# Seven block products in place of eight for the projections of attention heads 2 to 7

### Which function is being tuned?

```python
def _chunk_attention(q, k, v, q_g, k_g, rel_bias):      # CHUNK 64, ATT_LEFT_CHUNKS 8, T 512
    ...
    q = _rms(q, q_g).reshape(B, N, CHUNK, H, dh)
    k = _rms(k, k_g).reshape(B, N, CHUNK, H, dh)
    ...
    scores = jnp.einsum('bnqhd,bnkhd->bnhqk', q, kb).astype(jnp.float32) * (dh ** -0.5)
    ...
    bias_idx = jnp.clip(dist, -MAX_REL, MAX_REL) + MAX_REL
    bias = rel_bias.astype(jnp.float32)[:, bias_idx]
    ...
    scores = jnp.where(valid[None, :, None, None, :], scores + bias[None, None], -jnp.inf)
    p = jax.nn.softmax(scores, axis=-1).astype(v.dtype)
    out = jnp.einsum('bnhqk,bnkhd->bnqhd', p, vb)
    return out.reshape(B, T, H * dh)

def second_block(x, c, norm_g, w_ada, b_ada, w_in, q_norm_g, k_norm_g, rel_bias, ...):
    ...
        h = _rms(x, norm_g[l]) * (1.0 + scale[:, None, :]) + shift[:, None, :]
        proj = h @ w_in[l]                              # 512 x 2048 by 2048 x 8192
        a_q, a_k, a_v, a_z, g_q, g_f, g_i, g_z = jnp.split(proj, offsets, axis=-1)
        hs = (B, T, ATT_HEADS, ATT_HEAD_DIM)            # 8 heads of 128
        att = _chunk_attention(a_q.reshape(hs), a_k.reshape(hs), a_v.reshape(hs), ...)
        att = att * jax.nn.silu(a_z)
        hg = _hgrn2(g_q, g_f, g_i, lbs[l], hg_norm_g[l]) * jax.nn.silu(g_z)
        y = jnp.concatenate([att, hg], axis=-1) @ w_out[l]
        x = x + gate[:, None, :] * y
```

### Which lines change?

Heads 0 and 1 stay as they were. In heads 2 to 7, query and key form one pair of tiles, value and gate another. A pair is a product of a 2 x 2 matrix of weight blocks (two tiles by two halves of the 2048 features) and a 2 x 2 matrix of activation blocks (halves of features by halves of tokens), computed as seven block products of 8 slices, each slice three matmuls of 256 columns. VectorE forms the four sums of weight blocks of each pair (128x1024), and the low parts of all seven blocks; ScalarE rounds the seven high parts. ScalarE copies two products of a pair from PSUM to SBUF, VectorE reads five with an addition or subtraction of 256 columns. Four sums or differences of activation blocks are formed once, mostly during head 1, and split as well; the high and the low part of one quarter of the activations are saved to DRAM ahead of it, and come back for the next stage (`hg`), whose first projection takes its slices in another order. The transposes of a head's values and weights, the weighing of the values and the gate move to the following head's first pair (head 7's into the first projection of `hg`). The outputs of heads 0 to 6 go to DRAM and come back later. All eight heads are written out, without a loop. A scaled activation is kept in place in `Y`, no longer in a ring of buffers.

```diff
@@ -47,6 +47,9 @@
 NATT = 8
 NHG = 8
 
+NPLAIN = 2
+NPAIR = 2 * (NATT - NPLAIN)
...
+        SPLIT_AT = (1, 2, 3, 5, 6, 7, 4)
+        PAIR_FROM = (raw_block(0, 0), block_sums[0], block_sums[1], raw_block(0, 1), block_sums[0], block_sums[1],
+                     raw_block(1, 1))
+        PAIR_FIRST = (ps_s[:, 0, 0:TOKENS], ps_t[:, 0, 0:TOKENS])
+        PAIR_SECOND, PAIR_LONG = ps_p[:, slot("fast", 0), 0:TOKENS], ps_p[:, slot("fast", 1), 0:TOKENS]
+        PAIR_OUT = ((qkv2[:, 0, :], qkv2[:, 1, :]), (qkv2[:, 2, :], wk[:, 3, :]))
+        EARLY_K, LATE_K = slice(0, HALF_K), slice(HALF_K, KT)
+        def pair_no(i, v):
+            return 2 * (i - NPLAIN) + v
...
+            def save_late():
+                sp.wait_ge(moving_hi, 1 + 3 * KT)
+                sp.dma_start(block_spill[0], act_hi[:, EARLY_K, LATE_TOKENS].bitcast(F32)).then_inc(s_saved[0], 16)
+                sp.wait_ge(moving, 1 + 3 * KT)
+                sp.dma_start(block_spill[1], act_lo[:, EARLY_K, LATE_TOKENS].bitcast(F32)).then_inc(s_saved[1], 16)
...
+            pair_hi = (
+                lambda k: act_hi[:, k, EARLY_TOKENS], lambda k: T_SHORT[:, k, :] if k < 4 else T_LONG[:, k - 4, :],
+                lambda k: T_MID[:, k, :], lambda k: act_hi[:, HALF_K + k, EARLY_TOKENS],
+                lambda k: act_hi[:, k, LATE_TOKENS], lambda k: act_hi[:, HALF_K + k, LATE_TOKENS],
+                lambda k: act_lo[:, k, LATE_TOKENS])
+            pair_lo = (
+                act_lo[:, EARLY_K, EARLY_TOKENS], y_lows[:, EARLY_K, EARLY_TOKENS], y_lows[:, LATE_K, LATE_TOKENS],
+                act_lo[:, LATE_K, EARLY_TOKENS], y_lows[:, EARLY_K, LATE_TOKENS], act_lo[:, LATE_K, LATE_TOKENS],
+                y_lows[:, LATE_K, EARLY_TOKENS])
+            def pair_product(q, n, hooks=None):
+                i, v = q // 2 + NPLAIN, q % 2
+                pe.wait_ge(block_split.sem, block_split.at("pair", q, SPLIT_AT[n]))
+                if q == 0 and n in (1, 2, 4, 6):
+                    pe.wait_ge(token_split, {1: 2, 2: 3, 4: 4, 6: 5}[n])
+                if n == 0:
+                    if v == 0:
+                        pe.wait_ge(scores_free.sem, scores_free.at("att", i - 1, 3))
+                    else:
+                        pe.wait_ge(probsT_ready.sem, probsT_ready.at("att", i - 1, 3))
+                        pe.wait_ge(probs_low.sem, probs_low.at("att", i - 1, 3))
+                elif n in (1, 2) and q:
+                    pe.wait_ge(bank_read.sem, bank_read.at("pair", q - 1, 3 + n))
+                elif n in (1, 2):
+                    w = slot("fast", n - 1)
+                    pe.wait_ge(evac[w], half("att", NPLAIN - 1, 2 + (n - 1)) + 2)
+                elif n == 3:
+                    pe.wait_ge(corner_copied.sem, corner_copied.at("pair", q, 1))
+                else:
+                    pe.wait_ge(bank_read.sem, bank_read.at("pair", q, (2, 1, 3)[n - 4]))
+                wh, wl = fast_slot(n, w_hi), fast_slot(n, w_lo)
+                o = (PAIR_FIRST[v], PAIR_SECOND, PAIR_LONG, PAIR_FIRST[v], PAIR_LONG, PAIR_SECOND, PAIR_LONG)[n]
+                for k in range(HALF_K):
+                    c, hi, lo = slice(k * P, (k + 1) * P), pair_hi[n](k), pair_lo[n][:, k, :]
+                    mm(o, wh[:, c], hi, start=n < 3 and k == 0, stop=False, skip_group_check=True)
+                    mm(o, wh[:, c], lo, start=False, stop=False, skip_group_check=True)
+                    last = mm(o, wl[:, c], hi, start=False, stop=k == HALF_K - 1, skip_group_check=True)
+                    if k == HALF_K - 1:
+                        last.then_inc(product_done.sem, 1)
+                    if hooks and k in hooks:
+                        hooks[k]()
...
+            def att_pairs(i):
+                v = qkv2[:, 2, :]
+                keys, values = pair_no(i, 0), pair_no(i, 1)
...
+                def score(t):
+                    scores("att", i, t, qk2_hi, qk2_lo, (qkv2, tp2))
+                pair_product(keys, 0)
+                if i > NPLAIN:
+                    turn_value("att", i - 1, 2, v, QT)
+                pair_product(keys, 1)
+                if i > NPLAIN:
+                    turn_head(i - 1, (0, 1))
+                pair_product(keys, 2)
+                if i > NPLAIN:
+                    turn_head(i - 1, (2, 3))
+                pair_product(keys, 3)
+                pair_product(keys, 4)
+                if i > NPLAIN:
+                    weigh_head(i - 1)
+                pair_product(keys, 5)
+                pair_product(keys, 6)
+                pair_product(values, 0, {2: lambda: square_sum(0)})
+                pair_product(values, 1, {2: lambda: square_sum(1)})
+                pair_product(values, 2, {2: lambda: score(0), 6: lambda: score(1)})
+                pair_product(values, 3)
+                score(2)
+                pair_product(values, 4)
+                score(3)
+                pair_product(values, 5)
+                pair_product(values, 6)
+            loop(pe, "att", lambda i: att(i) if i < NPLAIN else att_pairs(i), head=NATT)
...
+            def first_recurrence():
+                s, done = slot("hg", 0), []
+                def step(k, passes, last=False):
+                    c = slice(k * P, (k + 1) * P)
+                    wh, wl, hi, lo = w_hi[:, s, c], w_lo[:, s, c], act_hi[:, k, :], act_lo[:, k, :]
+                    for w, x in passes(wh, wl, hi, lo):
+                        ins = mm(ps_p[:, s, :], w, x, start=not done, stop=last)
+                        done.append(k)
+                    return ins
+                pe.wait_ge(w_split, tile_no("hg", 0, 0) + 2)
+                pe.wait_ge(evac[s], half("hg", 0, 0) + 1)
+                pe.wait_ge(bank_read.sem, bank_read.at("pair", NPAIR - 1, 4))
+                head = NATT - 1
+                hooks = {0: lambda: turn_value("att", head, 2, qkv2[:, 2, :], QT), 5: lambda: turn_head(head, (0, 1)),
+                         7: lambda: turn_head(head, (2, 3))}
+                for at, k in enumerate(range(HALF_K, KT)):
+                    step(k, lambda wh, wl, hi, lo: ((wh, hi), (wh, lo), (wl, hi)))
+                    if at in hooks:
+                        hooks[at]()
+                pe.wait_ge(s_add[0], RESTORED)
+                for k in range(HALF_K):
+                    step(k, lambda wh, wl, hi, lo: ((wh, hi), (wl, hi)))
+                pe.wait_ge(s_add[1], RESTORED)
+                for k in range(HALF_K):
+                    ins = step(k, lambda wh, wl, hi, lo: ((wh, lo),), last=k == HALF_K - 1)
+                    if k == 4:
+                        weigh_head(head)
+                ins.then_inc(proj_done, 1)
 
...
+            def pair_high(q, n):
+                pair_landed(act, q, n)
+                pair_slot_free(act, q, n)
+                fn(fast_slot(n, w_hi), PAIR_FROM[n], ACT.Copy).then_inc(block_hi.sem, 1)
...
+            def first_form(q):
+                act.wait_ge(product_done.sem, product_done.at("pair", q, 1))
+                if q % 2:
+                    act.wait_ge(s_att, 16 * (q // 2 + NPLAIN))
+                fn(PAIR_OUT[q % 2][1][:, EARLY_TOKENS], PAIR_FIRST[q % 2], ACT.Copy).then_inc(corner_copied.sem, 1)
+            def first_corner(q):
+                act.wait_ge(product_done.sem, product_done.at("pair", q, 4))
+                fn(PAIR_OUT[q % 2][0][:, EARLY_TOKENS], PAIR_FIRST[q % 2], ACT.Copy).then_inc(corner_copied.sem, 1)
...
+            def att_pairs(i):
+                keys, values = pair_no(i, 0), pair_no(i, 1)
+                tail = i > NPLAIN
+                pair_high(keys, 6)
+                if tail:
+                    gate_softplus(i - 1)
+                else:
+                    t_high(1)
+                first_form(keys)
+                if tail:
+                    value_highs(i - 1)
+                else:
+                    t_high(3)
+                pair_high(keys, 3)
+                if tail:
+                    gate_sigmoid(i - 1)
+                    probsT_att(i - 1, 0)
+                    probsT_att(i - 1, 1)
+                pair_high(keys, 4)
+                if tail:
+                    probsT_att(i - 1, 2)
+                    probsT_att(i - 1, 3)
+                first_corner(keys)
+                pair_high(keys, 5)
+                for n in range(2):
+                    pair_high(values, n)
+                pair_norm(i, 0)
+                pair_high(values, 2)
+                pair_rows(i, 0)
+                pair_norm(i, 1)
+                pair_high(values, 6)
+                high("att", i, 0, qk2_hi, qkv2)
+                pair_rows(i, 1)
+                first_form(values)
+                pair_high(values, 3)
+                high("att", i, 1, qk2_hi, qkv2)
+                pair_high(values, 4)
+                for t in range(2):
+                    exps("att", i, t, tp2[:, 0, :])
+                first_corner(values)
+                pair_high(values, 5)
+                exps("att", i, 2, tp2[:, 0, :])
+                if i < NATT - 1:
```

(193 more changed lines are left out.)

371 lines of the change are left out of this document (287 added, 84 removed).

### What does the profiler show before the change?

How to read it: one execution, slowest core, us unless ns; L and a number is a source line. 1 busy time by engine, 2 the same in 40 slices (tenths; PEclk the granted TensorE clock), 3 DMA queues, 4 the chain that set the end, 5 groups by cost and what they waited for, 6 DMA issues and landing times.

```text
span 1857.9 us, 26478 instructions
## 1 busy us (share of the span) xinstructions
PE 1851.6 (100%) x9142; PEld 1553.5 (84%) x9142; DVE 1285.2 (69%) x1847; ACT 830.6 (45%) x1227; POOL 210.6 (11%) x203
## 2 busy tenths in 40 slices
PE   9999999999999999999999999999999999999999
PEld 8888888888888887887788888888888888888999
DVE  6766678888888877667844444455566666659986
ACT  6543433333333373233644444444555455557333
POOL 3500000000000003443000000000222222111111
PEclk9999999999999999999999999999999999999999
DMA  7344145444444435765222222221212212223442
GB/s 285 113 151 189 68 159 181 172 160 165 178 160 160 179 114 196 247 239 201 87 83 93 93 92 72 93 93 68 85 74 90 90 68 90 79 80 127 150 155 92
DMA packets 52002, 244.85 MB, mean 132 GB/s; under 512 B 5864, under 2 KB 7400, under 8 KB 32624
## 3 DMA queue, kind: packets, MB, share of 16 engines
q1 hardware_dynamic: 51504, 241.02, 36.7%
q10 hardware_dynamic: 448, 3.17, 0.4%
HBM read 235.75 MB, written 8.41 MB: 131 GB/s over the span
## 4 chain that ended last, share of the span: by engine, by line
PE 94%; DVE 4%; issue 1%; ACT 1%; POOLq 0%; DVEq 0%; another core or an unknown queue 0%; ACTq 0%
PE ps_p L729 25%; PE ps_p L731 25%; PE ps_p L730 25%; PE ps_o L894 1%; PE ps_s L1090 1%; PE ps_t L1188 1%; PE ps_t L1189 1%; PE ps_t L1187 1%; PE ps_t L878 1%; PE ps_s L1188 1%; PE ps_s L1187 1%; PE ps_s L1189 1%; PE ps_x L748 1%; DVE act_lo L2238 1%; PE ps_s L868 0%
## 5 line engine op out<-in xcount | busy, mean ns | idle before, releaser
L729 PE MATMUL ps_p<-act_hi,w_hi 128*128 128x512 f32 x2080 | 832.6, 400 | 0.3 <-DVE w_lo L1739 0.3
L731 PE MATMUL ps_p<-act_hi,w_lo 128*128 128x512 f32 x2080 | 812.0, 390 | 0.0
L730 PE MATMUL ps_p<-act_lo,w_hi 128*128 128x512 f32 x2080 | 810.6, 390 | 0.0
L731 PEld LDWEIGHTS ps_p<-act_hi,w_lo 128*128 128x128 f32 x2080 | 390.4, 188 | 85.2
L729 PEld LDWEIGHTS ps_p<-act_hi,w_hi 128*128 128x128 f32 x2080 | 391.0, 188 | 75.2 <-issue 1.2
L730 PEld LDWEIGHTS ps_p<-act_lo,w_hi 128*128 128x128 f32 x2080 | 391.4, 188 | 73.4 <-issue 0.7
L1211 ACT ACTIVATE w_hi<-raw 128x2048 fp32r<-128x2048 f32 x141 | 269.5, 1912 | 270.1 <-PE ps_p L731 251.4
L1734 DVE TENSOR_TENSOR w_lo<-raw,w_hi 128x2048 fp32r<-128x2048 f32 x139 | 318.7, 2293 | 72.2 <-ACT w_hi L1211 60.5
L2029 DVE CUSTOM_DVE_ANT_0 mkv<-mkv,c_all 128x1024 f32<-128x1024 f32 x96 | 146.0, 1557 | 3.3 <-DVE wk L1776 2.9
L2677 POOL TENSOR_TENSOR ssq_a<-ssq_a,wk 128x512 f32<-128x512 f32 x15 | 36.3, 2420 | 724.8 <-ACT wk L1475 724.8
L2697 POOL TENSOR_TENSOR hz<-hqk,hd 128x128 f32<-128x128 f32 x48 | 34.2, 713 | 728.6 <-DVEq L2403 690.0
(11 more groups left out here) (435 smaller groups left out, 2578.5 us busy)
## 6 DMA issues: line engine op xcount, KB each, us to landing
raw<-wt_dram SPq DMA_DIRECT2D x146, 1024.0 KB, 4.8
mkv<-ada_dram SPq DMA_DIRECT2D x96, 512.0 KB, 4.4
raw<-wt_dram SPq DMA_DIRECT2D x20, 512.0 KB, 4.8
qkv<-xT_dram SPq DMA_DIRECT2D x16, 256.0 KB, 2.9
spill_dram<-Y SPq DMA_DIRECT2D x16, 256.0 KB, 2.2
out_dram<-wk SPq DMA_DIRECT2D x15, 256.0 KB, 2.1
Y<-xT_dram SPq DMA_DIRECT2D x3, 1024.0 KB, 10.7
mem_raw<-memT_dram SPq DMA_DIRECT2D x4, 512.0 KB, 11.9
```

The costliest lines, as they stand in the source:

```text
L729: mm(o, wh, hi[:, k, 0:n], start=at == 0, stop=False)
L730: mm(o, wh, lo[:, k, 0:n], start=False, stop=False)
L731: last = mm(o, wl, hi[:, k, 0:n], start=False, stop=at == KT - 1)
```

### How fast was the old version?

| | before |
|---|---|
| device time, median of 3 runs | 1859.79 us (1859.77 to 1860.6) |
| span of the profiled execution | 1857.9 us |
| PE (TensorE matmuls) busy | 1851.6 us, 100% of the span |
| PEld (weight loads) busy | 1553.5 us, 84% |
| DVE (VectorE) busy | 1285.2 us, 69% |
| ACT (ScalarE) busy | 830.6 us, 45% |
| POOL (GpSimd) busy | 210.6 us, 11% |
| chain that ended last | PE 94%, DVE 4%, issue 1%, ACT 1% |

### What did the forecast say?

VectorE was to become the bound, with 46.3 us of work a head against TensorE's floor of 45.9. Sum: 1859.8 - 12.6 (six heads) + 4 (ends) = 1851 us, between 1839 and 1864 us, faster with 0.70.

### Did it help?

Run time went up by 2.3%.

The changed kernel takes 1903.12 us (median of 4 runs, 1901.09 to 1903.74), against 1859.88 us for the kernel before, over four runs each: slower by 2.3%, ratio 1.0229, 95% interval 1.0215 to 1.0244.

The account below looks back on a forecast made before the run.

Parts of the forecast that it names:

- which were to save 12.6 us: Heads 2 to 7: a head of about 47.8 us, a gain of 2.1 us in each of six.
- TensorE bounds the stage: Heads of the kernel before: TensorE busy for all of a head's 49.9 us, VectorE for 24.25, ScalarE for 21.57.
- What seven products save: Each pair's matmuls on TensorE: 19.8 us against 21.8, 2.0 us less; two pairs save 4.0 us a head, floor 45.9.
- VectorE becomes the bound by its amount of work: Paired heads: 46.3 us of VectorE work, as much as TensorE's floor, plus 1 to 3 us of waits, head about 47.8.
- The clock: TensorE's granted clock, read as full in both profiled stretches of the kernel before; matmul times were taken from these.
- The ends: Activation sums and splits around head 1, the way into the pairs and out to the next stage: 4 us lost.
- The other side: Heads 2 to 7: VectorE waits 4 us or more, head 50.3 us or longer, about 1866 us; slower given 0.18.

### Why was the prediction wrong?

**The outcome and its cause.** The kernel became 43 us slower (1903.1 against 1859.9 us) because TensorE now waits for VectorE at points where a small step (above all the low part of transposed probabilities and of a key) stands behind 1.2 us block operations in VectorE's fixed order. In heads 3 to 7 TensorE idles 6.5 us a head, where it idled not at all, and in three of these five heads a stretch behind the waits runs at half the clock. Heads 2 to 7, which were to save 12.6 us, take 33.8 us more. With VectorE's block lows and weight sums cut to 128 of 1024 columns and nothing else changed, the kernel took 1854.4 us and a head 47.2 us instead of 55.5: the block work on VectorE costs 49 us, more than the whole loss.

**TensorE bounds the stage: right for before, no longer after.** It was busy for all 49.9 us of a head; now for 49.1 of the 55.6 us of head 5.

**What seven products save: right in kind, over-sized.** A pair is two of a head's four projected tiles. The prediction gave 2.0 us a pair and a floor of 45.9 us a head. With VectorE's block work cut, the matmuls of 256 columns step at 0.121 us on average, not 0.118, so a pair takes 20.3 us against 21.8: 1.4 us saved, not 2.0. A head then takes 47.2 us, with a remaining wait of 0.7 us in it, so 2.7 us a head is what was saved where 4.0 us was the most foretold. The Trainium skill (TensorE: Matmul & The Clock Gate, Back-to-back issue gap) says that in a stream the spacing is set by weight load and matmul together, and gives N/2.4 + 2.5 ns for a matmul alone, by which an estimate is 109 ns at 256 columns and 216 ns at 512. The steps here are 121 and 227 ns, both above it, the short one by more of its length. The same section puts a stream of 512 columns at about 131 ns a matmul; the 227 ns measured here differ, and the measurement decides.

**VectorE becomes the bound by its amount of work: the step that failed.** The prediction counted 46.3 us of VectorE work in a head, held that against TensorE's 45.9 us, and added 1 to 3 us of waits, for a head of 47.8 us. VectorE's work is 43.1 us of a 55.6 us head: the sum added durations (1.23 us a block operation), while in the trace these start 1.14 us apart. And VectorE idles for 12.5 us, not 1 to 3, so its amount alone does not bind. What binds is where its work stands. Two needless reductions over 128x1024 in each of five heads cost 2.9 us in all when put where VectorE idles, and 25.1 us when put between the normalised keys and the scores. And with VectorE untouched, but the transposes of two probability tiles moved one block product later on TensorE, the kernel took 1885.9 us, 17.2 us less. An engine with a fifth of its time free still held up another one six times a head, since its instructions ran in the order written. The Trainium skill (TensorE: Matmul & The Clock Gate, Architectural detail) says the same of VectorE and ScalarE: strict first in, first out, with only weight loads pulled ahead on TensorE. The traces agree: VectorE goes from a burst in which TensorE waits 1.7 and 1.2 us for it to a gap of 5.1 us of its own. That gap is part of the same circle: VectorE waits for a rounded block from ScalarE, and ScalarE first waits 4.15 us for a product of the delayed TensorE. No run changed ScalarE's order, so how much it adds to the loss stays open.

**The clock was left out.** The prediction read the granted clock as full in both stretches, and took it as given. In the changed kernel it does not always hold. In head 5, after 3.0 us in which TensorE worked 0.73 us, the granted clock was 0.51 (the 1.2 GHz level) for the next 3.5 us, with 18 matmuls where 31 fit at the full clock. In head 3, with the same waits, the clock stayed at 1.00 and TensorE was busy for 47.6 us. Heads 4, 5 and 6, at mean clocks of 0.94, 0.97 and 0.97, were busy for 50.1, 49.1 and 48.8 us. By that difference the half clock cost 2.5, 1.5 and 1.2 us there and 5.2 us in heads 3 to 7. Another 1 us a head is slower work at the full clock: with VectorE's block work cut TensorE is busy for 46.5 us of a head and not 47.6, and the difference lies in longer steps of products (0.6 us) and of small matmuls (0.4 us). More waiting brought more of the half clock: the reductions put ahead of the scores added 2.2 us of waiting a head and lengthened it by 5.7 us, at a mean clock of 0.89. With the transposes moved, the clock was 1.00 in heads 2 to 7. Head 3, at the full clock either way, became 2.4 us shorter by it, so about 12 of the 17.2 us are waits (an estimate from five such heads) and about 5 us are the clock. The Trainium skill (TensorE: Matmul & The Clock Gate, What's actually happening) tells of two states, 1.2 and 2.4 GHz, as the rows here show.

**The ends: 4 us foretold, 9.5 us measured.** The way into the pairs cost 2.1 us, and the first stretch of the next stage (`hg`) grew by 7.4 us: it now holds the last head's transposes and weighing and a wait of 1.7 us for the activations that come back from DRAM, at a mean clock of 0.97. A wait of 1.8 us for a VectorE read stands just ahead of it, in head 7's time. With the block work cut it still grew by 6.2 us (53.8 against 47.6) and the heads' entry by 0.7, so that of the 14.2 us that its six heads save, only about 7 reach the end. That is why the kernel is just 0.3% faster even with VectorE's block work nearly gone.

**The other side, as foretold, was too mild.** It was put at 1866 us, for waits of 4 us or more a head. The direction was right, but it added VectorE's waits to VectorE's work, with no wait of TensorE, no half clock and no longer end; the measured head is 5.3 us above the 50.3 us named there.

### What carries over to other kernels?

Before an engine is given work up to the brim, don't compare its busy sum with the period: for each point where the bound engine waits, add up what stands ahead of the needed small step in the other engine's fixed order since its last input arrived. Where work moves from an engine that is full to one that is half free, test its price in two places of the order; here the same two instructions in each of five heads cost 2.9 us or 25.1 us. And price a cluster of waits on TensorE as a range: with the half clock behind it, and without.

### What did the hardware show that was not expected?

- The same two waits of 1.7 and 1.2 us, close together, had a stretch at half the clock behind them in heads 4, 5 and 6 of the changed kernel (mean clock 0.94, 0.97, 0.97) and none in heads 3 and 7 (1.00). Head 2, whose code is the same in the kernel with the transposes moved, took 55.7 us at 0.94 in one and 53.0 us at 1.00 in the other, though it started within 0.1 us of the same time. A difference of 2 us between two such kernels can thus be the clock alone. In the kernel with the transposes moved, waits of 1.5 and 1.0 us that stand apart left the clock at 1.00.
- Halving the columns of a matmul from 512 to 256 took its step from 0.227 to 0.121 us, 53% and not 50%. Seven eighths of the columns thus cost 93% of the time (20.3 of 21.8 us).
